# Nine tiles of branch A's gate multiplied beside the last attention head, and masks issued ahead of weight loads

## The diff under test

Nine of the 32 `za` tiles get their matmuls as quanta between the last head's steps, in bank 7. VectorE copies each product in fp32 to SBUF that is free by then (the projection weights' buffers, which are now one allocation per pair, the spatial weights' staging tile, and a new 2 KB per partition). In the gate stage ScalarE takes SiLU of these nine from SBUF, after `vb` and ahead of the other `za` tiles, of which 23 stay on TensorE. Their weights (the first 512 columns of `za`) are loaded when head number 5 in the order starts. In the last head, GpSimd issues a part of the gate weights behind the mask of a diagonal step, and only at the first of the two steps of a key block (`not which`: the core's own blocks).

```diff
+NZ = 9
@@ quanta_of(p)
-    if p + 1 == NH:
-        return [0] * len(steps)
+    total = 8 * NZ if p + 1 == NH else NQUANTA
...
+        done = min(total, done + n)
+    out[-1] = total
@@ psum_uses()
-    units += [("za",) + x for x in tiles()]
+    units += [("za",) + x for x in tiles()[NZ:]]
@@ buffers
+        wz = wqkv[0][...][:, 0:4096]...                 # bf16 weights, 8 x 512
+        zraw = [wqkv[1]... F32, 6 tiles] + [wst..., 2 tiles] + [zmore..., NZ - 8 tiles]
@@ GpSimd, in the loop over all steps
+                if n == FIRST[p] and p == 5:
+                    e.wait_ge(s_proj, NPROJ * 6)
+                    for ch in range(2):
+                        e.dma_start(out=wz[:, :, ch * 256:(ch + 1) * 256],
+                                    in_=w_in_d[:, C_ZA + ch * 256:C_ZA + (ch + 1) * 256].rearrange(
+                                        "(dc p) c -> p dc c", p=128)).then_inc(s_wz, 16)
-                if p == NH - 1 and step_weights < 8:
-                    if step_weights == 0:
-                        e.wait_ge(s_proj, NPROJ * NH)
-                    gate_weights(step_weights // 2, step_weights % 2)
-                    step_weights += 1
                 if i_d >= 0 and not which:
                     e.wait_ge(s_exp, n + 1)
                     (the mask)
+                if p == NH - 1 and step_weights < 8 and not which:
+                    (the same four lines)
@@ TensorE, quantum(p, k)
+                if p == NH:
+                    half, tg, c4 = tiles()[u]
+                    if u == 0 and q == 0:
+                        e.wait_ge(s_wz, 32)
+                    mm = e.matmul(bank(b), lhsT=wz[:, q, c4 * 128:(c4 + 1) * 128],
+                                  rhs=hT_own[:, q, tg * 512:(tg + 1) * 512], start=(q == 0), stop=(q == 7))
+                    if q == 7:
+                        mm.then_inc(s_proj, 1)
+                    return
@@ TensorE, gate stage
-            e.wait_ge(s_pev, evicted(NH - 1, NPROJ - 1))
+            e.wait_ge(s_pev, evicted(NH, NZ - 1))
...
-            for half, tg, c4 in tiles():
-                if tg == 0 and c4 == 0:
+            for n, (half, tg, c4) in list(enumerate(tiles()))[NZ:]:
+                if n in (NZ, 16):
                     e.wait_ge(s_wh[2 + half], 32)
                 channel_major(("za", half, tg, c4), WB[2 + half], hT_own, c4, tg)
@@ ScalarE, gate stage, after vb
             e.wait_ge(s_rs, 1)
+            e.wait_ge(s_pev, evicted(NH, NZ - 1))
+            for k, (half, tg, c4) in enumerate(tiles()[:NZ]):
+                e.activation(out=YA[:, half * 4 + c4, tg * 512:(tg + 1) * 512], in_=zraw[k], func=AF.Silu).then_inc(s_zr, 1)
+            e.wait_ge(s_zr, NZ)
@@ VectorE, proj_evict
+                if p == NH:
+                    e.tensor_copy(out=zraw[u], in_=bank(b)).then_inc(s_pev, 1)
```

More of the change, by code:

```diff
@@ L97, in quanta_of @@
         level = (low + high) / 2
-        if sum(max(0.0, (level + x) / 0.216) for x in want) < NQUANTA:
+        if sum(max(0.0, (level + x) / 0.216) for x in want) < total:
             low = level
@@ L105, in quanta_of @@
         n = min(int(owed + 0.5), 8 - done % 8)
-        done = min(NQUANTA, done + n)
+        done = min(total, done + n)
         owed -= n
         out.append(done)
-    out[-1] = NQUANTA
+    out[-1] = total
     return out
@@ L227, in build_nc @@
             hT_oth = sbuf(es1, "hT_oth", [128, 8, NOWN * 128], BF16)
-            V, KT, QT, wQ, wK, wV = [], [], [], [], [], []
+            V, KT, QT, wqkv, wQ, wK, wV = [], [], [], [], [], [], []
             for b_ in range(2):
@@ L233, in build_nc @@
                 QT.append(sbuf(es1, "QT%d" % b_, [128, NOWN * 128], BF16))
-                wQ.append(sbuf(es1, "wQ%d" % b_, [128, 8, 256], BF16))
-                wK.append(sbuf(es1, "wK%d" % b_, [128, 8, 256], BF16))
-                wV.append(sbuf(es1, "wV%d" % b_, [128, 8, 256], BF16))
+                wqkv.append(sbuf(es1, "wqkv%d" % b_, [128, 3, 8, 256], BF16))
+                for i, w_ in enumerate((wQ, wK, wV)):
+                    w_.append(wqkv[b_][:, i])
                 if b_ == 0:
@@ L250, in build_nc @@
             bias = sbuf(es1, "bias", [128, NBIAS], F32)
+            zmore = sbuf(es1, "zmore", [128, 512 * (NZ - 8)], F32)
             lamv = sbuf(es1, "lamv", [128, 4 * 64], F32)
@@ L261, in build_nc @@
             tB = [sbuf(es2, "tB%d" % i, [128, 512], BF16) for i in range(2)]
+        wz = wqkv[0][:].rearrange("p i k c -> p (i k c)")[:, 0:4096].rearrange("p (k c) -> p k c", k=8)
+        zraw = [wqkv[1][:].rearrange("p i k c -> p (i k c)").bitcast(F32)[:, i * 512:(i + 1) * 512] for i in range(6)]
+        zraw += [wst[:].rearrange("p g t -> p (g t)")[:, i * 512:(i + 1) * 512] for i in range(2)]
+        zraw += [zmore[:, i * 512:(i + 1) * 512] for i in range(max(0, NZ - 8))]
         MT = Z[:].rearrange("p s d -> p (s d)").rearrange("p (c t) -> p c t", c=8)
@@ L276, in build_nc @@
         s_wqkv = [[semaphore("s_w%s%d" % (c, i)) for c in "kqv"] for i in range(2)]
+        s_wz = semaphore("s_wz")
         s_wh = [semaphore("s_wh%d" % i) for i in range(NWB)]
@@ L308, in build_nc @@
         s_empty = [semaphore("s_empty%d" % i) for i in range(8)]
+        s_zr = semaphore("s_zr")
         s_wsb = semaphore("s_wsb")
@@ L478, in pool_program @@
                                     op=ALU.mult).then_inc(s_mask, 1)
+                if p == NH - 1 and step_weights < 8 and not which:
+                    if step_weights == 0:
+                        e.wait_ge(s_proj, NPROJ * NH)
+                    gate_weights(step_weights // 2, step_weights % 2)
+                    step_weights += 1
             for n in range(NWB, len(WSRC)):
@@ L769, in act_program @@
             e.wait_ge(s_rs, 1)
+            e.wait_ge(s_pev, evicted(NH, NZ - 1))
+            for k, (half, tg, c4) in enumerate(tiles()[:NZ]):
+                e.activation(out=YA[:, half * 4 + c4, tg * 512:(tg + 1) * 512], in_=zraw[k], func=AF.Silu).then_inc(s_zr, 1)
+            e.wait_ge(s_zr, NZ)
             for job, dst, func in (("za", YA, AF.Silu), ("u", YB, AF.Gelu_apprx_tanh)):
-                for half, tg, c4 in tiles():
+                for half, tg, c4 in tiles()[NZ if job == "za" else 0:]:
                     b, used = USE[(job, half, tg, c4)]
@@ L857, in proj_evict @@
                     u = FIRST_UNITS[u]
-                if u < 12:
+                if p == NH:
+                    e.tensor_copy(out=zraw[u], in_=bank(b)).then_inc(s_pev, 1)
+                elif u < 12:
                     dst = KT if u < 8 else QT
@@ L945, in dve_program @@
                 for u in range(DONE[n - 1] // 8 if n > FIRST[p] else 0, DONE[n] // 8):
-                    if p + 1 < NH:
-                        proj_evict(p + 1, u)
+                    proj_evict(p + 1, u)
                 for ob in range(3):
```

## What the kernel has to compute

```python
h = rms_norm(x, norm_g)                       # x: (4, 4096, 1024)
q, k, v, z_a, u, vb, z_b, g_a, g_b = split(h @ w_in)      # nine sections of 1024 columns
o = diff_attention(q, k, v, lam, slopes)      # 8 heads, two maps each, causal, ALiBi
o = rms_norm(o, subln_g) * (1 - lam_init)
y_a = o * silu(z_a)
y_b = gelu(u) * (w_s_causal @ layer_norm(gelu(vb)) + b_s) * silu(z_b)
merged = sigmoid(g_a) * (y_a @ w_a) + sigmoid(g_b) * (y_b @ w_b)
y = rms_norm(x + merged @ w_out) * final_g
```

## Baseline

| what | value |
|---|---|
| device time, three runs, us | 1327.28, 1346.15, 1462.93 (median 1346.15) |
| the profiled execution, us | 1326.86 |
| its span on the slowest core, us | 1325.8 |
| spans of the eight cores, us | 1319.5 to 1325.8 |
| TensorE busy, share of the span | 1233.2 us, 93% |
| ScalarE busy | 711.5 us, 54% |
| VectorE busy | 565.3 us, 43% |
| GpSimd busy | 133.4 us, 10% |
| TensorE in the chain that ended last | 82% |

### Its profile

One profiled execution on the slowest core, in us unless ns is written; L12 is line 12 of the kernel. 1 busy time (PEld: TensorE's weight loads), 2 busy tenths in 40 slices (PEclk: granted clock), 3 DMA queues, 4 the chain that ended last, 5 costly groups with the idle time before them and its releaser, 6 DMA issues.

```text
span 1325.8 us, 27351 instructions; the slowest of 8 cores (1319.5 to 1325.8 us)
## 1 busy us (share of the span) xinstructions
PE 1233.2 (93%) x9886; PEld 682.6 (51%) x9886; DVE 565.3 (43%) x1041; ACT 711.5 (54%) x1131; POOL 133.4 (10%) x184
## 2 busy tenths in 40 slices
PE   3689999999999999999998979999999999999997
PEld 2364575575565566465473634444555444444443
DVE  5763224224223323423435467830347412233367
ACT  5767787777777777676664564333333211111144
POOL 1001001002001002001111150010000001101000
PEclk9899999999999999999999968999999999999999
DMA  9932000004000003000000090234244205265024
GB/s 251 293 90 34 1 2 2 1 2 49 1 2 2 2 1 39 12 1 2 1 2 1 2 125 4 32 44 53 33 107 85 49 1 64 64 128 64 1 80 175
DMA packets 64193, 63.05 MB, mean 48 GB/s; under 512 B 2880, under 2 KB 53440, under 8 KB 64064
## 3 DMA queue, kind: packets, MB, share of 16 engines
q0 software_dynamic: 49920, 25.17, 15.5%
q1 hardware_dynamic: 14144, 36.12, 8.4%
HBM read 78.06 MB, written 8.39 MB: 65 GB/s over the span
## 4 chain that ended last, share of the span: by engine, by line
PE 82%; ACT 6%; DVE 4%; issue 4%; DMA 2%; POOL 1%; SPq 1%; ACTq 0%; DVEq 0%; POOLq 0%
PE psall L618 29%; PE psall L560 13%; PE psall L521 13%; PE psall L527 9%; PE psall L544 9%; ACT sb_P L756 5%; PE psall L686 4%; PE psall L635 3%; DMA sb_xt<-x 2%; POOL sb_P L477 1%; DVE sb_KT L861 1%; PE psall L493 1%; SPq L406 1%; PE psall L661 1%; PE psall L651 1%
## 5 line engine op out<-in xcount | busy, mean ns | idle before, releaser
L756 ACT ACTIVATE sb_P<-psall,sb_bias 128x256 bf16<-128x256 f32 (+3 forms) x696 | 498.4, 748 | 206.7 <-PE psall L544 203.0
L560 PE MATMUL psall<-sb_V,sb_P 128*128 128x130 bf16 x3192 | 278.7, 223 | 41.0 <-ACT sb_P L756 23.6
L618 PE MATMUL psall<-sb_hT_own,sb_wh 128*128 128x512 bf16 x1280 | 294.5, 379 | 0.0
L560 PEld LDWEIGHTS psall<-sb_V,sb_P 128*128 128x128 bf16 x3192 | 207.9, 98 | 125.8 <-issue 84.7
L618 PEld LDWEIGHTS psall<-sb_hT_own,sb_wh 128*128 128x128 bf16 x1280 | 123.3, 98 | 139.9
L544 PE MATMUL psall<-sb_QT,sb_KT 64*128 64x512 bf16 (+3 forms) x1060 | 181.3, 340 | 0.8 <-ACT sb_V L721 0.8
L783 ACT ACTIVATE sb_tA<-psall 128x512 bf16<-128x512 f32 x96 | 57.3, 597 | 219.4 <-PE psall L618 219.3
L477 POOL TENSOR_TENSOR sb_P<-sb_P,sb_trim 128x256 bf16<-128x256 bf16 x128 | 90.2, 705 | 603.2 <-ACT sb_P L756 603.1
L864 DVE CAST sb_V<-psall 128x512 bf16<-128x512 f32 x58 | 40.1, 691 | 161.5 <-PE psall L527 161.5
L544 PEld LDWEIGHTS psall<-sb_QT,sb_KT 64*128 64x128 bf16 x1060 | 50.8, 93 | 89.2 <-issue 47.9
L861 DVE CAST sb_KT<-psall 128x512 bf16<-128x512 f32 x63 | 43.5, 690 | 111.1 <-PE psall L521 111.1
(11 more groups left out here) (119 smaller groups left out, 1009.5 us busy)
## 6 DMA issues: line engine op xcount, KB each, us to landing
sb_xt<-x SPq DMA_DIRECT2D x32, 512.0 KB, 14.1
sb_wh<-w_in POOLq DMA_DIRECT2D x24, 512.0 KB, 11.4
sb_o_n<-x SPq DMA_DIRECT2D x8, 512.0 KB, 10.4
sb_YA<-x SPq DMA_DIRECT2D x8, 512.0 KB, 10.9
out<-sb_o_n SPq DMA_DIRECT2D x16, 256.0 KB, 2.1
out<-sb_YA SPq DMA_DIRECT2D x16, 256.0 KB, 2.2
sb_wK<-w_in POOLq DMA_DIRECT2D x4, 512.0 KB, 8.4
sb_wQ<-w_in POOLq DMA_DIRECT2D x4, 512.0 KB, 12.7
```

Of the source, the lines that this page charges most:

```text
L560: mm = e.matmul(reg, lhsT=P[n % NP][:, m, i * 128:(i + 1) * 128], rhs=V[p % 2][:, NOWN * which + j, :], start=first, stop=False, skip_grou ...
L618: mm = e.matmul(bank(b), lhsT=wt[:, dc, c4 * 128:(c4 + 1) * 128], rhs=srcT[:, dc, tg * 512:(tg + 1) * 512], start=(dc == 0), stop=(dc == 7))
L756: ex = e.activation(out=P[n % NP][:, :, a:b], in_=S[:, :, a:b], func=AF.Exp, scale=0.125, bias=bias[:, col:col + 1])
```

## Expected

The prediction took TensorE to bound the gate stage. From 1326.9 us it subtracted 15.6 for nine tiles and 4 for a shorter head, and added 1 for an eviction wait: 1308 us, range 1299 to 1321.

## On the chip

Run time went down by 1.1%.

| | before | after |
|---|---|---|
| device time, median of all runs, us | 1336.84 (1327.28 to 1462.93) | 1312.26 (1311.64 to 1313.2) |
| ratio of the undisturbed runs | 1 | 0.9891, 95% interval 0.9878 to 0.9904 |
| spans of the cores in the profiled run, us | 1319.5 to 1325.8 | 1306.5 to 1311.6 |
| mean granted clock of the cores | 0.974 to 0.977 | 0.989 to 0.994 |

Some of the eight-core runs of before are disturbed, with a time some per cent longer; the ratio leaves them out. Of 1327.3 us the kernel gained 1.09%, 14.5 us.

The account below looks back on a forecast made before the run.

Parts of the forecast that it names:

- the gate stage's saving: Gate stage: TensorE bounds it, with branch A's gate tiles every 1.73 us, so nine fewer save 15.6 us.
- The full clock in the head: Last head: inserted tiles keep TensorE active, so its clock, granted only half before, stays up.
- SiLU from SBUF at no cost: Gate stage: nine SiLUs cost ScalarE about 9 x 0.6 us, counted as nothing because it idles two thirds of the time.
- Nothing gained from the clock behind the head: After the head: TensorE's seventh tile waits for VectorE's finalization, ending 12 us after the last step whatever the clock.
- TensorE busy for nine tenths of the fuller head: Last head with the tiles: 31.6 us of TensorE work at nine tenths busy takes 35 us.
- the head would get 4 us shorter, less 1 us for an eviction wait: Last head: it holds the added work and still shortens by 4 us from 39 us; an eviction wait adds 1 us.
- At full clock the head's own matmuls come to about half, 16 us: Last head: its 202 matmuls, nominally busy 32.8 us at half clock, come to about 16 us at full clock.
- 31.6 us of TensorE, at nine tenths busy 35 us: Last head: its own 16 us plus 15.6 us of inserted matmuls set its length at 35 us.
- One more eviction wait costs under 1 us: Moved tiles: one additional wait for an eviction costs under 1 us, entered as 1 us in the sum.
- The masks ahead of the weight issues: Last head: issuing masks first helps, as 6.0 us of TensorE's idle time ended with a mask; no separate gain booked.

## Looking back

### Why the prediction was right and where it was wrong

**The main cause.** The time fell by 14.5 us because nine tiles left the stage where TensorE was the limit, and nearly found room beside the last attention head (from TensorE's last projection matmul to the first row-sum matmul of the gate stage, on the slowest core). The stage behind the head got shorter by 15.6 us (521.63 to 506.03), and the head longer by 2.1 us (38.97 to 41.07). With 72 matmuls that nobody reads ("ballast") beside the head, and no tile removed from the gate stage, the kernel took 1327.13 us, ratio 1.001 to before: the added arithmetic costs nothing there.

**The room has two sources.** With the 72 matmuls of ballast the head took 39.33 us. Their 15.6 us came from idle time, which fell from 9.4 to 3.4 us, from the busy time of the head's own matmuls, which fell from 29.6 to 20.4 us as the granted clock went from 0.55 to 1.00, and for 0.4 us from a longer head. 96 matmuls did not fit (43.62 us, 4.3 us more for 5.2 us of work). With 56 the head took 38.71 us, only 0.6 us less than with 72 for 3.5 us less work, and TensorE idled 5.6 us ahead of its PV matmuls (those of the product with V): there the length hardly follows TensorE's work, and waits hold it up. At half the clock the 72 would not have fitted. This is an estimate, since no run showed it: two row-sum matmuls of 512 columns took 0.81 us to the next start at the low clock (0.50), 72 of these are 29 us, and 9.4 us were idle.

**Right:** the gate stage's saving, 9 x 1.73 = 15.6 us, measured 15.60. The full clock in the head, 1.00 on all eight cores. SiLU from SBUF at no cost: ScalarE takes 5 us for the nine and waits for TensorE again 4 us later. Nothing gained from the clock behind the head: TensorE still meets VectorE's finalization 12.2 us after the head's end, with 1.27 us of new idle time, and with ballast, where the clock was full and no tile had moved, the stretch behind the head took 521.70 us against 521.63. TensorE busy for nine tenths of the fuller head: 36.8 of 41.07 us.

**Wrong: the head would get 4 us shorter, less 1 us for an eviction wait.** It became 2.1 us longer, 5 us off in the sum; 1308 us was forecast and 1312.3 us measured. (That the head started 0.7 us earlier on the slowest core is within the spread of the cores, and hides a part of the miss.)

The step that failed is "At full clock the head's own matmuls come to about half, 16 us". TensorE was busy for 36.8 us in the head (overlapping matmuls counted once), 15.6 of them for the tiles at 0.216 us each, so 21.2 us were the head's own (20.4 with ballast), 0.7 of the 29.6 us before and not half. A part of such busy time is the modelled end of a matmul before a gap; it is in the nine tenths too, which the prediction took from 18.1 of 20 us. This term alone accounts for the miss: the prediction's own sum with 21.2 in place of 16 is (21.2 + 15.6) / 0.9 = 40.9 us, against 41.07 measured. The trace of before already had the ratio, since the clock fell only about 4 us into its head. Six PV matmuls took 0.45 us at the full clock and 0.74 us at the low one, and a pair of score matmuls 0.21 and 0.33 us, from start to the next group's start:

```profile
767.54 0.51 PE L560 MATMUL psall<-sb_V,sb_P 128*128 128x130 bf16 x6 [0.58 <-POOL sb_P L477]
767.99 0.28 PE L544 MATMUL psall<-sb_QT,sb_KT 64*128 64x256 bf16 x2
768.20 0.29 PE L560 MATMUL psall<-sb_V,sb_P 128*128 128x130 bf16 x2
...
778.80 0.81 PE L560 MATMUL psall<-sb_V,sb_P 128*128 128x130 bf16 x6 [0.52 <-POOL sb_P L477]
779.54 0.39 PE L544 MATMUL psall<-sb_QT,sb_KT 64*128 64x256 bf16 x2
779.87 0.40 PE L560 MATMUL psall<-sb_V,sb_P 128*128 128x130 bf16 x2
```

After the change six PV matmuls took 0.44 us. The Trainium skill, page "TensorE: Matmul & The Clock Gate", section "Back-to-back issue gap", gives a sustained spacing of about 81 ns for 128 columns with a weight load each, where the isolated one is 56 ns. The trace shows 73 ns (0.44 us by six, 130 columns), between the two, so it agrees that such matmuls in a stream are not as short as isolated ones.

Two more steps were too low, and their errors overlap with this one and do not add to it.

- "31.6 us of TensorE, at nine tenths busy 35 us" takes the head to be as long as TensorE's work asks. With 56 matmuls of ballast TensorE was busy for 32.9 us, about as much as forecast, and the head took 38.7 us: 2.4 us were waits for masks and 2.3 us for exponentials. That was with the weight issues ahead of the masks; how far it holds in the new order, no run shows. In the changed kernel with its 36.8 us of work the nine tenths came out.
- "One more eviction wait costs under 1 us": real tiles cost 2.05 us more than ballast of the same size in the same order (41.38 against 39.33 us). In the rows of that kernel 1.4 us are waits for evictions: 0.6 us ahead of tiles, since all share one bank, and 0.8 us of the row sums for the last one, which stands in VectorE's queue behind two copies of attention's output. (In the changed kernel they are 1.0 and 0.8 us.) What the rest is was not tried apart.

**The masks ahead of the weight issues** were forecast to help, with 6.0 us of waits for masks as the stock. Alone, on the kernel before, the new order shortens the head from 38.97 to 36.66 us (ratio 0.9987, 0.9976 to 0.9999). With the nine tiles in place it is worth 0.3 us of the head, and undoing it left the ratio at 0.9891. Both parts draw on the same idle time, so their gains do not add.

**Left open:** what length the head would have at full clock with the new order and less work than nine tiles. With five tiles in the new order the clock fell to 0.86 or 0.87 and the head was 38.6 to 39.5 us long; the time was 1318.25 us (ratio 0.993), so the four further tiles are worth 5 to 6 us.

### What to carry to other kernels

Price work that is moved beside a wait-bound stage by the room in that stage, and find the room by ballast: matmuls that nobody reads, in the amount to be moved, tell in one run whether it is free, and one size more and one less show where the room ends. Price the stage's own matmuls at the higher clock from rows at that clock, not by halving: here they kept 0.7 of their time, and that alone was enough for the miss. Do not book a shorter stage because the clock will rise; this one took 38.97 us at 0.55 and 38.71 us at 1.00 with the added work in it. Real tiles cost 2 us more here than matmuls alone, since all share one bank and their evictions queue behind other work of the same engine.

### What the runs showed of the hardware that was not expected

- The granted clock fell to 0.50 about 4 us into the head of before and stayed there to its end. Ahead of the fall the single idle times of TensorE in the head were 0.7 and 0.6 us, and none in that head is longer than 1.3 us. With 56 matmuls of ballast it stayed at 1.00 on six of eight cores and was 0.96 on two; with five tiles it was 0.86 or 0.87.
- Halving the clock did not double the time of a stream of short matmuls: six PV matmuls (130 columns) took 0.74 us at the low clock and 0.44 or 0.45 us at the full one, and pairs of score matmuls (64 rows, 256 columns) 0.33 and 0.21 us, to the start of the next group.
- A head of 38 steps is as long at a clock of 0.55 (38.97 us) as at 1.00 with 56 more matmuls in it (38.71 us).
